# Last combine of a mixture-of-experts layer on ScalarE, VectorE and GpSimd instead of TensorE, and the first expert's weight split moved to GpSimd

**Profiler page.** How to read it: one execution, slowest core, us unless ns; L and a number is a source line. 1 busy time by engine, 2 the same in 40 slices (tenths; PEclk the granted TensorE clock), 3 DMA queues, 4 the chain that set the end, 5 groups by cost and what they waited for, 6 DMA issues and landing times.

```text
span 1839.8 us, 22599 instructions
## 1 busy us (share of the span) xinstructions
PE 1703.0 (93%) x8539; PEld 1405.2 (76%) x8539; DVE 964.0 (52%) x1160; ACT 750.6 (41%) x869; POOL 174.4 (9%) x324
## 2 busy tenths in 40 slices
PE   6999999999989989999999898189999999999967
PEld 1249977885559989999998787178888888888843
DVE  0351003553321273222223555858989889898847
ACT  0231114662112022121112223157787878777753
POOL 2017101110000000000000000100000000000012
PEclk9999999999999999999999998589999999999988
DMA  9787212004421111221114435179999999999957
GB/s 342 262 254 247 77 55 75 1 1 144 159 71 44 38 36 32 63 71 52 52 48 142 173 105 205 33 292 416 410 421 412 413 415 411 417 414 409 410 178 274
DMA packets 136923, 371.37 MB, mean 202 GB/s; under 512 B 10211, under 2 KB 68619, under 8 KB 112146
## 3 DMA queue, kind: packets, MB, share of 16 engines
q1 hardware_dynamic: 113440, 289.92, 41.7%
q0 software_dynamic: 18496, 62.95, 9.7%
q10 hardware_dynamic: 4914, 17.49, 2.4%
HBM read 327.63 MB, written 47.91 MB: 204 GB/s over the span
## 4 chain that ended last, share of the span: by engine, by line
PE 87%; DVE 7%; DMA 3%; issue 2%; ACT 1%; SPq 0%; POOL 0%; DVEq 0%; ACTq 0%; PEldq 0%; POOLq 0%
PE ps L1563 22%; PE ps L1565 22%; PE ps L1564 22%; PE ps L1546 4%; PE ps L1690 3%; PE ps L1671 2%; PE ps L1753 2%; PE ps L1730 2%; PE ps L1877 2%; PE ps L1680 1%; DMA bada<-in_b_ada_dram 1%; PE ps L1827 1%; PE ps L1672 1%; PE ps L1920 1%; DVE qT L1177 1%
## 5 line engine op out<-in xcount | busy, mean ns | idle before, releaser
L1074 DVE TENSOR_TENSOR mlo<-mraw,mhi 128x2048 fp32r<-128x2048 f32 x192 | 430.5, 2287 | 14.7 <-ACT mhi L909 13.6
L909 ACT CAST mhi<-mraw 128x2048 fp32r<-128x2048 f32 x192 | 358.4, 1914 | 34.7 <-DMA mraw<-in_w_e_down_dram 31.8
L1563 PE MATMUL ps<-hTh,ring_r 128*128 128x384 f32 x864 | 291.5, 337 | 10.1 <-DVE Y L1248 4.0
L1565 PE MATMUL ps<-hTh,ring_r 128*128 128x384 f32 x864 | 290.6, 336 | 0.0
L1564 PE MATMUL ps<-hTl,ring_r 128*128 128x384 f32 x864 | 290.5, 336 | 0.0
L1563 PE MATMUL ps<-mhi,xTh 128*128 128x512 f32 x512 | 204.9, 400 | 3.9 <-DVE xTl L1074 2.4
L1565 PE MATMUL ps<-mhi,xTl 128*128 128x512 f32 x512 | 201.7, 394 | 0.0
L1564 PE MATMUL ps<-mlo,xTh 128*128 128x512 f32 x512 | 201.3, 393 | 0.0
L1563 PEld LDWEIGHTS ps<-hTh,ring_r 128*128 128x128 f32 x864 | 163.8, 190 | 11.5 <-DVE Y L1248 4.6
L1564 PEld LDWEIGHTS ps<-hTl,ring_r 128*128 128x128 f32 x864 | 163.8, 190 | 0.0
L1565 PEld LDWEIGHTS ps<-hTh,ring_r 128*128 128x128 f32 x864 | 163.5, 189 | 0.0
(11 more groups left out here) (304 smaller groups left out, 2564.2 us busy)
## 6 DMA issues: line engine op xcount, KB each, us to landing
mraw<-in_w_e_gate_dram SPq DMA_DIRECT2D x64, 1024.0 KB
mraw<-in_w_e_up_dram SPq DMA_DIRECT2D x64, 1024.0 KB
mraw<-in_w_e_down_dram SPq DMA_DIRECT2D x64, 1024.0 KB, 7.3
aring<-in_w_ada_dram SPq DMA_DIRECT2D x24, 1024.0 KB
ring_f<-in_w_in_dram SPq DMA_DIRECT2D x80, 256.0 KB, 4.4
y_d<-yy ACTq DMA_DIRECT2D x32, 512.0 KB, 7.8
y_d<-zrow POOLq DMA_DIRECT2D x68, 128.0 KB, 2.3
kc<-in_cache_attn_k_dram SPq DMA_DIRECT2D x8, 1024.0 KB, 5.8
```

The source lines that it names most:

```text
L909: nc.scalar.copy(mhi[j][:], mraw[j][:]).then_inc(s["gu_hi" if j < 4 else "d_hi"], 1)
L1074: V.tensor_tensor(out, value, high.bitcast(F32), ALU.subtract).then_inc(sig, 1)
L1563: mm(out, xh, wh, start=start, stop=False)
L1565: return mm(out, xl, wh, start=False, stop=stop)
```

**Timings so far.**

| | us |
|---|---|
| median of 3 runs (1837.87 to 1841.71) | 1839.17 |
| the profiled execution's own time | 1841.71 |
| its span in the profile | 1839.8 |
| PE busy in the span | 1703.0 (93%) |
| DVE busy | 964.0 (52%) |
| ACT busy | 750.6 (41%) |
| POOL busy | 174.4 (9%) |
| the routing on DVE, first operation to its table | 1151.8 to 1186.3 |
| first product of the expert loop on PE | 1196.5 |
| PE busy in 1270 to 1370 | 100.0 of 100 |
| first gather issue of the last combine on POOL | 1786.7 |
| first operation of the last combine on DVE | 1800.1 |
| last operation on DVE (`yo` of the ninth tile) | 1835.5 to 1836.8 |

**Task.**

```python
def moe_ffn(h, experts, weights, w_gate, w_up, w_down):
    ...
    def expert_block(args):
        xblk, e = args
        return (jax.nn.silu(xblk @ w_gate[e]) * (xblk @ w_up[e])) @ w_down[e]

    yb = lax.map(expert_block, (xb, blk_e)).reshape(P, D)
    y_assign = yb[dest][jnp.argsort(order)].reshape(T, TOP_K, D)
    return jnp.einsum('tkd,tk->td', y_assign, weights.astype(h.dtype))

def trunk_layer(x, c, ...):
    ...
    x = x + gt1 * mix
    h2 = (rmsnorm(x, norm2_g) * (1 + sc2) + sh2).reshape(n * L, D_MODEL)
    experts, weights = route(h2, w_group, b_group, w_expert, b_expert)
    ffn = moe_ffn(h2, experts, weights, w_e_gate, w_e_up, w_e_down).reshape(n, L, D_MODEL)
    x = x + gt2 * ffn
    ...
y_prompt = rmsnorm(xp, final_g)
y_sample = rmsnorm(xs, final_g)
```

**Patch.** The weighted sum of the two gathered results leaves PE: ACT multiplies the first by its weight, DVE multiplies the second and adds (one `scalar_tensor_tensor`), then DVE multiplies by gate2 and adds to x, now with all operands in SBUF. The last scaling leaves DVE: ACT multiplies by the reciprocal root into `ys`, and POOL multiplies `ys` by final_g into `yo`. The first expert's gate and up weights are split later and elsewhere: ACT makes the four high parts behind the routing's two exponentials instead of around the last logits, and POOL makes the four low parts instead of DVE. The first expert's down weights are loaded behind the second expert's gate and up weights instead of ahead of them. The diff, cut to its core:

```diff
@@ -481,9 +481,9 @@
             sp.wait_ge(s["unit_used"], NADA + NU)
             load_gate_up(0)
+            sp.wait_ge(s["routed"], 1)
+            load_gate_up(1)
             load_down(0)
-            load_gate_up(1)
-            sp.wait_ge(s["routed"], 1)
             vec_all(sp, fg[:], final_g, D, s["mods3"])
             load_mod(sp, gate2, 5, s["mods3"])
@@ -671,6 +671,12 @@
+            for j in range(4):
+                pool.wait_ge(s["gu_hi"], j + 1)
+                nc.gpsimd.tensor_tensor(out=mlo[j][:], in0=mraw[j][:], in1=mhi[j][:].bitcast(F32), op=ALU.subtract
+                                        ).then_inc(s["gu_lo"], 1)
             pool.wait_ge(s["route_done"], 1)
@@ -718,6 +724,12 @@
+            for t in range(NT):
+                pool.wait_ge(s["f_sc"], t + 1)
+                if t >= 2:
+                    pool.wait_ge(s[f"f_out{t % 2}"], 16 * (t // 2))
+                nc.gpsimd.tensor_tensor(out=yo[:, t % 2, :], in0=ys[:, t % 2, :], in1=fg[:], op=ALU.mult
+                                        ).then_inc(s["f_done"], 1)
@@ -923,15 +930,12 @@
-                if t == NT - 1:
-                    weights_high(0, (0, 1))
                 act.wait_ge(s["n2_tr"], t + 1)
...
             logits_out(NT - 1)
-            weights_high(0, (2, 3))
@@ -965,6 +974,7 @@
             GU, LAST_UP, DN = (0, 1, 2), (3,), (4, 5)
+            weights_high(0, GU + LAST_UP)
             rows_high(0, 0)
@@ -1011,19 +1021,31 @@
-            for r in range(2):
-                act.wait_ge(s[f"y_out{r}"], 16 * (E // 2))
+            def weigh(t):
+                act.wait_ge(s[f"ya_in{t % 4}"], 32 * (t // 4 + 1))
+                nc.scalar.activation(ya[:, t, :], ya[:, t, :], ACT.Copy, scale=wts[:, 0, t:t + 1]
+                                     ).then_inc(s["f_w"], 1)
+
+            def scaled(t):
+                act.wait_ge(s["f_ri"], t + 1)
+                wait(act, s["f_done"], t - 1)
+                nc.scalar.activation(ys[:, t % 2, :], x1[:, t, :], ACT.Copy, scale=sumsq[:, 3, t:t + 1]
+                                     ).then_inc(s["f_sc"], 1)
+
+            weigh(0)
+            weigh(1)
             for t in range(NT):
-                for k in range(2):
-                    nc.scalar.activation(diag[:, t, k, :], ident[:], ACT.Copy, scale=wts[:, k, t:t + 1]
-                                         ).then_inc(s["f_w"], 1)
-            for t in range(NT):
-                act.wait_ge(s["f_x"], t + 1)
+                if t + 2 < NT:
+                    weigh(t + 2)
+                if t >= 1:
+                    scaled(t - 1)
+                act.wait_ge(s["f_sq"], 2 * t + 1)
                 nc.scalar.activation(yq[:], x1[:, t, :], ACT.Square, accum_out=sumsq[:, 2, t:t + 1]
                                      ).then_inc(s["f_sq"], 1)
-                act.wait_ge(s["f_sq"], t + 1)
+                act.wait_ge(s["f_sq"], 2 * t + 2)
                 nc.scalar.activation(sumsq[:, 3, t:t + 1], sumsq[:, 2, t:t + 1], ACT.Sqrt, scale=1.0 / D,
                                      bias=eps[:, 0:1]).then_inc(s["f_rt"], 1)
+            scaled(NT - 1)
@@ -1326,16 +1348,7 @@
-            weights_low(0, (0,))
             log_bias(NT - 2)
-            weights_low(0, (1,))
             log_bias(NT - 1)
@@ -1448,7 +1461,12 @@
             V.tensor_copy(eids[:], ocmp2[:]).then_inc(s["routed"], 1)
-            weights_low(0, (2, 3))
@@ -1512,20 +1530,20 @@
             def combine(t):
                 side = int(t == NPT)
-                dve.wait_ge(s["f_mm"], t + 1)
-                link(V.tensor_tensor(ya[:, t, :], bank(2 * (t % 4), 2), gate2[:, side, :], ALU.mult))
-                V.tensor_tensor(x1[:, t, :], x1[:, t, :], ya[:, t, :], ALU.add).then_inc(s["f_x"], 1)
+                dve.wait_ge(s[f"ya_in{t % 4}"], 32 * (t // 4 + 1))
+                dve.wait_ge(s["f_w"], t + 1)
+                link(V.scalar_tensor_tensor(out=ya[:, t, :], in0=yb[:, t, :], scalar=wts[:, 1, t:t + 1],
+                                            in1=ya[:, t, :], op0=ALU.mult, op1=ALU.add))
+                link(V.tensor_tensor(ya[:, t, :], ya[:, t, :], gate2[:, side, :], ALU.mult))
+                wait(dve, s["f_sq"], 2 * t)
+                V.tensor_tensor(x1[:, t, :], x1[:, t, :], ya[:, t, :], ALU.add).then_inc(s["f_sq"], 1)
 
             combine(0)
             for t in range(NT):
                 if t + 1 < NT:
                     combine(t + 1)
                 dve.wait_ge(s["f_rt"], t + 1)
-                link(V.reciprocal(sumsq[:, 3, t:t + 1], sumsq[:, 3, t:t + 1]))
-                if t >= 2:
-                    dve.wait_ge(s[f"f_out{t % 2}"], 16 * (t // 2))
-                V.scalar_tensor_tensor(out=yo[:, t % 2, :], in0=x1[:, t, :], scalar=sumsq[:, 3, t:t + 1],
-                                       in1=fg[:], op0=ALU.mult, op1=ALU.mult).then_inc(s["f_done"], 1)
+                V.reciprocal(sumsq[:, 3, t:t + 1], sumsq[:, 3, t:t + 1]).then_inc(s["f_ri"], 1)
@@ -1972,17 +1990,6 @@
-            for t in range(NT):
-                pe.wait_ge(s["f_w"], 2 * t + 2)
-                wait(pe, s["f_x"], t - 3)
-                pe.wait_ge(s[f"ya_in{t % 4}"], 32 * (t // 4 + 1))
-                for h in range(2):
-                    c = slice(h * 512, (h + 1) * 512)
-                    mm(ps[:, 2 * (t % 4) + h, :], diag[:, t, 0, :], ya[:, t, c], start=True, stop=False)
-                    last = mm(ps[:, 2 * (t % 4) + h, :], diag[:, t, 1, :], yb[:, t, c], start=False, stop=True)
-                last.then_inc(s["f_mm"], 1)
```

More of the change, by code:

```diff
@@ L300, in build @@
         yq = at("yq", [P, D], RING + 80 * KB)
-        diag = at("diag", [P, NT, 2, P], RING + 84 * KB)
+        ys = at("ys", [P, 2, D], RING + 84 * KB)
         ps = psum("ps", [P, 8, 512])
@@ L326, in build @@
             o_w o_idx o_xg o_pe o_act o_dve o_dn o_out
-            mods3 ya_in0 ya_in1 ya_in2 ya_in3 f_w f_mm f_x f_sq f_rt f_out0 f_out1 f_done
+            mods3 ya_in0 ya_in1 ya_in2 ya_in3 f_w f_sq f_rt f_ri f_sc f_out0 f_out1 f_done
             link_dve link_pool""".split()
@@ L904, in _ @@
             mixture_high(1)
[L906 to L909, removed]
             def logits_out(t):
@@ L940, in _, with weights_high @@
             nc.scalar.activation(sm[:, 3, :], sm[:, 2, :], ACT.Exp).then_inc(s["picks"], 1)
+            def weights_high(e, js):
+                for j in js:
+                    act.wait_ge(landed[j], LAST_IN[j] + (e + 1) * 16)
+                    nc.scalar.copy(mhi[j][:], mraw[j][:]).then_inc(s["gu_hi" if j < 4 else "d_hi"], 1)
             def rows_high(e, r):
@@ L1449, in _, with weights_low @@
             V.tensor_copy(eids[:], ocmp2[:]).then_inc(s["routed"], 1)
-            weights_low(0, (2, 3))
+            def weights_low(e, js):
+                for j in js:
+                    k = "gu" if j < 4 else "d"
+                    dve.wait_ge(s[k + "_hi"], e * (4 if j < 4 else 2) + (j % 4 + 1))
+                    split_rest(mlo[j][:], mraw[j][:], mhi[j][:], s[k + "_lo"])
             def rows_low(e, r):
```

**After the run.** The edit cost 1.5% of the run time.

The kernel after the change takes 1867.09 us (median of 4 runs, 1866.51 to 1868.21) against 1838.52 us before (1836.89 to 1841.71): a ratio of 1.0154, 95% interval 1.0141 to 1.0167, or 28.6 us more. The profiled executions have spans of 1863.0 and 1839.8 us, 23.2 us apart. The profiled execution of before was the slowest of its four (1841.71 us), and part of the spread lies ahead of the change: the same code reached its first routing operation at 1151.8 us in that execution and at 1148.4 us in the run with the second part alone.

The account below looks back on a forecast made before the run. VectorE was taken to set the pace in the routing and the last combine, blocked there by GpSimd's SBUF reads. 1839 + 13 (routing) + 15 (combine) = 1867 us, between 1849 and 1878 us.

Parts of the forecast that it names:

- +13 us in the routing: Routing, 1150 to 1186 us: four GpSimd subtractions, 17.6 us, less 3 us overlapped, less 1.7 us from earlier logits: +13 us.
- +15 us in the last combine: Last combine, after 1786 us: nine GpSimd products alternate with VectorE's operations, ending at 1854.5 against 1839.8 us: +15 us.
- Its mechanism: Routing and last combine: VectorE and GpSimd shut each other out while both read SBUF; the second to issue blocks.
- The sign: Whole kernel: slower, at 0.90, inferred from a GpSimd copy taking 1.28 instead of 0.18 us beside a VectorE subtraction.
- The price of GpSimd's operations: GpSimd products in routing and combine: 4.4 us for 2048 elements (between 2.2 and 6.5 us), 2.2 us for 1024.
- 3 us that pass beside other operations: Routing: of GpSimd's 17.6 us, 3 us run beside other operations and are taken off.
- the earlier logits: Before the routing: last logits, ready at 1149.92 us, read at 1151.61 us behind a weight split; 1.7 us back.
- the end was put at 9.5 us: After the combine's 1845 us: square, root, scaling, last product, store and hand-offs add about 9.5 us.
- The later load of the down weights: First expert's down weights, behind the gate and up weights, still some 10 us before needed: no cost.
- The other side: Whole kernel: no blocking, no ring stall; combine starts about 5 us earlier, routing saves 1.7 us: 1835 us; faster 0.06.

Follow-up runs that it names:

- the second part alone: From the kernel before, only the last combine moved to ScalarE, VectorE and GpSimd; first expert's weights split and loaded as before: 1855.66 us, ratio 1.0090.

**Why the prediction was right, and where its terms were off.**

The prediction was 1867 us, as a sum of +13 us in the routing and +15 us in the last combine over 1839 us; 1867.1 us was measured. Its mechanism stands, but both terms were off by 1.6 to 1.7 us, in opposite directions. That the total came within 0.1 us is luck; single executions of one kernel differ by more.

**The cause.** In this kernel VectorE (DVE) and GpSimd did not run operations that read two SBUF tiles at the same time; the later one waited until the other had ended. After the change seven operations of 128x32 in the routing took 14.23 instead of 1.54 us beside four subtractions on GpSimd, and DVE's operations in the combine took 3.25 instead of 1.23 us, seven times. These waits are 12.7 of the 13.0 us by which the routing grew and, by the run named next, 12.4 of the 16.7 us by which the combine grew. The cause is shown by the run in which GpSimd was busy as long with memsets, which read nothing, in place of its subtractions and products: the combine's DVE operations fell back to 1.23 us, those of the routing to 0.19 us, and the time fell from 1867.1 to 1848.8 us. The routing gave back only 7.0 of its 13.0 us there, as DVE's copies now waited for the memsets (6.9 instead of 1.1 us). By the Trainium skill, page "SBUF — State Buffer", section "Who interferes with whom", DVE and GpSimd share a second port pair as an exclusive lock, and an operation of DVE with two SBUF inputs contends only with a GpSimd operation that reads SBUF; the changed kernel (3.25 us) and the run with memsets (1.23 us) agree.

**Read from the trace of before.** The sign was to be had from one row: a copy of one element per partition on GpSimd that took 1.28 instead of 0.18 us and ended with a DVE subtraction. That this would also hold in the other direction, GpSimd holding DVE, the row does not show; it was inferred, and it was right.

**The price of GpSimd's operations: right, with luck.** Taken as 4.4 and 2.2 us for 2048 and 1024 elements, the middle between one and three streams at a memset's rate (2.2 to 6.5 us for 2048). No row said that the middle would fit. Measured: 17.89 us for four, 4.47 us each, and 2.35 us alone. The Trainium skill's "GPSIMD Engine Reference", section "3.1 Elementwise — side-by-side cycle accounting", has 4497 ns for an addition of two inputs of 2048 float32 elements; this trace agrees (4.47 us for a subtraction).

**The routing, +13 us predicted: about 1.6 us too much.** Step: 17.6 us of GpSimd less 3 us that pass beside other operations, less 1.7 us from the earlier logits. The first subtraction passed almost wholly beside operations that read PSUM, wrote a constant or reduced one tile, so that 4.9 us of the 17.9 cost nothing and 13.0 us were left, not 14.6. The logits were read 0.04 instead of 1.69 us behind their product, 1.65 us back, as said. Sum about +11.4 us; with the first expert's split moved and the combine left as before, the kernel took 10.8 us more (between 6 and 14 us by the interval). (In the one profiled pair another 1.0 us came back because PE's 16 router products took 2.61 instead of 3.63 us. That is not the change: with the combine changed alone they took 2.53 us. The stretch of the kernel before shows a granted clock of 0.50, the lower level of 1.2 GHz, the one after a mean of 0.73.)

**The combine, +15 us predicted: 1.7 us too little.** GpSimd's first product was to start when the gathers are issued, 24 us after the first; it did. Four tiles done by then, five left at 3.85 us, seven products in between: DVE was to end its last addition 58 us after the first gather issue, and it ended after 57.5 us. What was missed lies behind that: the end was put at 9.5 us, without a size for each of its parts, and it was 12.3 us. Until the last store was over it took 9.2 us; the rest is a term that the sum did not have. GpSimd, now the last to work, drains for 5.65 us behind its last product and is 2.8 us later than the last store. With the ninth product moved to VectorE this stretch was 2.3 us shorter. Why the drain takes that long, no run shows.

**The later load of the down weights, predicted to cost nothing: right.** From the routing's table to the first gather of the combine it was 600.4 us before and 600.1 us after.

**The other side.** The strongest case for a faster kernel was 1835 us, with no blocking and no stall. In the run in which GpSimd only wrote, nothing held DVE's operations in the combine, and still the stretch from its first gather issue to the end was 57.4 us against 53.1 us before: the longer chain over ScalarE, the wait for GpSimd behind its gathers and the drain cost 4.3 us more than DVE's earlier start (5.7 us in that run) brings. The drain ended 2.8 us behind the last store there; the rest is not taken apart. So by that run moving the work would not have paid in the combine as it is built, blocking or not.

**What to carry to other kernels.**

Before moving an elementwise operation to GpSimd, ask what VectorE does at that moment: if its operations read two SBUF tiles, the two run in turn, and a small operation on a critical chain waits for a whole long one (0.19 us became 4.43 us). Look in the trace of before for short GpSimd operations whose duration varies; each long one that ends with a VectorE operation shows who shuts out whom. Ask also what an engine that is given the last operation of a program does to close: here GpSimd brought 5.65 us of its own to the end.

**What was new of the hardware.**

- In the routing one waiting VectorE operation got in after each GpSimd operation, even though GpSimd's next was ready: the last three subtractions in a row let exactly three operations of 128x32 through, which ended at 1166.3, 1170.7 and 1175.2 us.
- The kinds differ: while GpSimd only wrote SBUF, VectorE's two-tile operations ran at full speed (1.23 us), but five copies of 128x32 took 1.19 us on average instead of 0.18 us. The Trainium skill's "SBUF — State Buffer", section "Who interferes with whom", counts copies among the operations that can take the shared pair; this run agrees (1.19 us).
- GpSimd's drain at the end of the program finished 5.65 us behind its last product or memset in each of four executions.
